# A two-block network on one core: a new opening stage, a joined mask and maximum, semaphores cleared without barriers, and weights loaded before their stage

## What was changed

- The opening loads the token tiles ahead of `w_ada`, sums all eight slabs in four lanes of one PSUM bank, and makes the columns by four transposes of one copied bank in place of 32 small products. The first two token tiles are turned before the sums. The rows for later are summed by sixteen products of 128 columns for each loaded unit, in place of four of 512 and a further product, and are stored from four partitions.
- The first slab of `w_in` is loaded within the opening, into the two slab places that are used first.
- `end_stage` with its barrier is gone: `retire` notes the semaphores, and GpSimd clears them inside a later stage.
- The recurrent branch loads the first two parts of `w_rnn_o` itself, and the waits for its last stores move to the end of `linear`. `linear` takes its first items by k and not by output.
- Filling products (`keep_running`) go from 15 to 5 in `linear` and from 14 to 6 in one output projection.
- In the attention the mask is as wide as the keys, and one `tensor_tensor_reduce` adds it and takes the maximum.

```diff
-    def end_stage(self):
-        self.nc.clear_and_free_semaphores(self.stage_sems)
+    def retire(self):
+        self.retired += self.stage_sems
         self.stage_sems, self.next_sems = self.next_sems, []
-        self.nc.all_engine_barrier()
+    def clear_retired(self):
+        if self.retired:
+            self.nc.clear_and_free_semaphores(self.retired)
+            self.retired = []
     def keep(self, name, shape, dt=F32):
         return self.ctx.enter_context(self.nc.sbuf_tensor(name, shape, dt))
...
-def opening(core, inp, tables, tiles, hT, mod_rows):
+def opening(core, inp, tables, tiles, hT, mod_rows, first_slab):
     nc = core.nc
     n = len(tiles)
-    RUN = 2 * D
-    BANKS = RUN // BANK
-    EARLY = 4
+    RUN = LANES * BANK
     w = inp["w_ada"][0].rearrange("(k p) n -> p k n", p=P)
...
-        unit = lambda u: slab[:, u].rearrange("p (l n) -> p l n", l=LANES)
-        row = lambda c: xt[0:1, c // 2, row_cols(c)]
+        unit = lambda u: slab[:, u].rearrange("p (k n) -> p k n", k=LANES)
+        lane = lambda l: slice(l * LANE, (l + 1) * LANE)
+        sums_of = lambda c: (ps_m, ps_r)[c % 2]
+        first_rows = lambda tile, c: tile[0:P:LANE, c]
+        first_slab.place(slab[:, 0:2].rearrange("p u n -> p (u n)"))
...
                 load_rows(0)
+                for i, (x_rows, _, _) in enumerate(tiles):
+                    sp.dma_start(xt[:, i], x_rows).then_inc(x_loaded[i], 16)
                 for k in range(KD):
                     sp.dma_start(slab[:, k], w[:, k, 0:RUN]).then_inc(w_loaded[k], 16)
-                for i, (rows, _, _) in enumerate(tiles):
-                    sp.dma_start(xt[:, i], rows).then_inc(x_loaded[i], 16)
                 load_rows(1)
+                sp.wait_ge(bias_cleared, 1)
+                for c in range(PARTS):
+                    sp.dma_start(first_rows(bias, c), inp["b_ada"][0, part_cols(c)].rearrange("(l n) -> l n", l=LANES)) \
+                        .then_inc(bias_loaded, 16)
                 for u in range(2 * PARTS):
-                    if u == 0:
-                        sp.wait_ge(half_streamed, 1)
-                    if u == LANES:
-                        sp.wait_ge(streamed, 1)
+                    sp.wait_ge(streamed, u + 1)
                     sp.dma_start(unit(u), w[:, u % 2 * LANES:(u % 2 + 1) * LANES, part_cols(u // 2)]).then_inc(u_loaded[u], 16)
-                for j, m in enumerate(FIRST_ROWS):
-                    sp.wait_ge(turned, j + 1)
-                    sp.dma_start(xt[0:1, j], inp["b_ada"][:, m * D:(m + 1) * D]).then_inc(bias_loaded, 16)
+                sp.wait_ge(u_used, 2)
+                first_slab.load(sp)
                 for c in range(PARTS):
                     sp.wait_ge(row_taken, c + 1)
-                    sp.dma_start(mod_rows[c // 2:c // 2 + 1, row_cols(c)], row(c)).then_inc(row_stored, 16)
+                    sp.dma_start(mod_rows[c // 2, row_cols(c)].rearrange("(l n) -> l n", l=LANES), first_rows(rows, c)) \
+                        .then_inc(row_stored, 16)
...
+                nc.gpsimd.memset(bias[:], 0.0).then_inc(bias_cleared, 1)
...
-                pe.wait_ge(made, 4)
-                turn_rows_of(0)
-                pe.wait_ge(c_ready, 2)
-                for k0 in range(0, KD, LANES):
-                    for k in range(k0, k0 + LANES):
-                        pe.wait_ge(w_loaded[k], 16)
-                    for b in range(BANKS):
-                        for k in range(k0, k0 + LANES):
-                            lane = slice(k % LANES * LANE, (k % LANES + 1) * LANE)
-                            last = nc.tensor.matmul(ps[lane, b], cs[:, k], slab[:, k, b * BANK:(b + 1) * BANK],
-                                                    start=(k0 == 0), stop=(k0 == KD - LANES))
-                    last.then_inc(half_streamed if k0 == 0 else streamed, 1)
-                pe.wait_ge(picked, 3)
-                for which in range(2):
-                    pe.wait_ge(sums_copied[which], BANKS // 2)
-                for f in range(2 * KD):
-                    last = nc.tensor.matmul(ps_c[:, 2 * f:2 * f + 2], sums[:, f * P:(f + 1) * P], pick[:],
-                                            start=True, stop=True)
-                last.then_inc(cols_done, 1)
-                def conditions(u):
-                    pe.wait_ge(u_loaded[u], 16)
-                    if u % 2 == 0 and u >= 2:
-                        pe.wait_ge(part_copied, u // 2)
-                    for l in range(LANES):
-                        last = nc.tensor.matmul(ps_m[l * LANE:(l + 1) * LANE, :], cs[:, u % 2 * LANES + l], unit(u)[:, l],
-                                                start=(u % 2 == 0), stop=(u % 2 == 1))
-                    last.then_inc(u_used, 1)
-                def sum_row(c):
-                    pe.wait_ge(part_copied, c + 1)
-                    if c >= 1:
-                        pe.wait_ge(row_taken, c)
-                    nc.tensor.matmul(ps_r[:], core.pick_wide[:], sums[:, c * BANK:(c + 1) * BANK], start=True, stop=True) \
-                        .then_inc(row_done, 1)
-                for i in range(n):
+                def turn_x(i):
                     pe.wait_ge(xn_ready, i + 1)
                     if i >= 2:
                         pe.wait_ge(half_a, i - 1)
...
                         last = nc.tensor.transpose(ps[:, i % 2 * 2 + k // 4, k % 4 * P:(k % 4 + 1) * P],
                                                    xt[:, i, k * P:(k + 1) * P], core.ident[:])
                     last.then_inc(turned, 1)
-                    if i >= 4 and i % 2 == 0:
-                        sum_row((i - 4) // 2)
-                    if 1 <= i <= 2 * PARTS:
-                        conditions(i - 1)
-                for c in range((n - 3) // 2, PARTS):
-                    sum_row(c)
+                def conditions(u):
+                    c, half = u // 2, u % 2
+                    pe.wait_ge(u_loaded[u], 16)
+                    if half == 0 and c >= 2:
+                        pe.wait_ge(row_taken, c - 1)
+                    for k in range(LANES):
+                        for l in range(LANES):
+                            last = nc.tensor.matmul(sums_of(c)[lane(l), 0:P], cs[:, half * LANES + k],
+                                                    unit(u)[:, k, l * P:(l + 1) * P],
+                                                    start=(half == 0 and k == 0), stop=(half == 1 and k == LANES - 1))
+                    last.then_inc(u_used, 1)
+                pe.wait_ge(made, 4)
+                turn_rows_of(0)
+                for i in range(2):
+                    turn_x(i)
+                pe.wait_ge(c_ready, 2)
+                for k in range(KD):
+                    pe.wait_ge(w_loaded[k], 16)
+                    for l in range(LANES):
+                        last = nc.tensor.matmul(ps_r[lane(l), :], cs[:, k], slab[:, k, l * BANK:(l + 1) * BANK],
+                                                start=(k == 0), stop=(k == KD - 1))
+                    last.then_inc(streamed, 1)
+                pe.wait_ge(sums_copied, 1)
+                for j in range(BANK // P):
+                    last = nc.tensor.transpose(ps_c[:, j * P:(j + 1) * P], sums[:, j * P:(j + 1) * P], core.ident[:])
+                last.then_inc(cols_done, 1)
+                for i in range(2, n):
+                    turn_x(i)
+                    conditions(i - 2)
                 turn_rows_of(1)
...
-                    if i == EARLY:
-                        act.wait_ge(streamed, 1)
-                        for b in range(0, BANKS, 2):
-                            nc.scalar.copy(sums[:, b * BANK:(b + 1) * BANK], ps[:, b]).then_inc(sums_copied[0], 1)
                 root(n - 1)
+                act.wait_ge(streamed, KD)
+                nc.scalar.copy(sums[:], ps_r[:]).then_inc(sums_copied, 1)
...
+                by_lane = lambda a: a.rearrange("p (l j) -> p l j", l=LANES)
+                turned_sums = ps_c[:].rearrange("p (j l r) -> p r l j", l=LANES, r=LANE)
                 for j in range(2):
-                    ch.mark(V.tensor_tensor(core.mods[:, j], ps_c[:, j:4 * KD:2], v1[:, at1["b_ada"]], ALU.add))
+                    ch.mark(V.tensor_tensor(by_lane(core.mods[:, j]), turned_sums[:, j], by_lane(v1[:, at1["b_ada"]]), ALU.add))
...
-                def take_sums(c):
+                def take_row(c):
                     dve.wait_ge(u_used, 2 * c + 2)
-                    V.tensor_copy(sums[:, c * BANK:(c + 1) * BANK], ps_m[:]).then_inc(part_copied, 1)
-                def take_row(c):
-                    dve.wait_ge(row_done, c + 1)
-                    dve.wait_ge(bias_loaded, 16 * EARLY_ROWS)
-                    V.tensor_tensor(row(c), ps_r[0:1, :], row(c), ALU.add).then_inc(row_taken, 1)
+                    dve.wait_ge(bias_loaded, 16 * PARTS)
+                    V.tensor_tensor(rows[:, c], sums_of(c)[:, 0:P], bias[:, c], ALU.add).then_inc(row_taken, 1)
                 for i in range(n):
```

(140 more changed lines are left out.)

17 lines of the change are left out of this document (8 added, 9 removed).

## What the kernel has to compute

```python
def first_block(x, c, ctx, c_ctx, w_ada, b_ada, ...):
    mod_lat = (silu(c) @ w_ada + b_ada)[:, None, :]
    mod_ctx = silu(c_ctx) @ w_ada + b_ada
    sh1, sc1, gt1, sh2, sc2, gt2 = split(mod_lat, 6)
    csh1, csc1, ... = split(mod_ctx, 6)
    h_lat = rms_norm(x, norm_mix_g) * (1 + sc1) + sh1      # 1024 tokens x 1024
    h_ctx = rms_norm(ctx, norm_mix_g) * (1 + csc1) + csh1  # 256 tokens x 1024
    y_lat = token_mixer(h_lat, h_ctx, ..., w_in, ...)      # starts with h @ w_in
    x = x + gt1 * y_lat
    x = x + gt2 * hier_moe(rms_norm(x, norm_ffn_g) * (1 + sc2) + sh2, ...)
    return rms_norm(x, final_norm_g)

def second_block(x, ...):
    u = rmsnorm(x, norm1_g); proj = u @ w_in
    branch_a = (rg_lru(conv(x_r)) * gelu(y_r)) @ w_rnn_o
    branch_b = mla_attention(...)       # causal, 8 heads, 1024 tokens
    x = x + (sigmoid(g_a) * branch_a + sigmoid(g_b) * branch_b) @ w_out
    return x + hier_moe_2(rmsnorm(x, norm2_g), ...)

def mla_attention(...):                 # the part that is touched
    for s0 in range(0, S, 128):
        s = q[s0:s0 + 128] @ k[:s0 + 128].T * scale
        mask = arange(s0 + 128)[None, :] <= (s0 + arange(128))[:, None]
        p = softmax(where(mask, s, -inf))
        o = p @ v[:s0 + 128]
```

## The kernel as it stood

| | |
|---|---|
| time, median of three runs | 3273.21 us (3271.75 to 3282.59) |
| the profiled execution's own time | 3278.94 us |
| its span | 3276.8 us |
| TensorE busy (PE) | 2915.8 us, 89% |
| VectorE busy (DVE) | 1279.0 us, 39% |
| ScalarE busy (ACT) | 816.6 us, 25% |
| GpSimd busy (POOL) | 306.9 us, 9% |
| mean rate of the memory over the span | 219 GB/s |

### Its profile

One profiled execution on the slowest core, in us unless ns is written; L12 is line 12 of the kernel. 1 busy time (PEld: TensorE's weight loads), 2 busy tenths in 40 slices (PEclk: granted clock), 3 DMA queues, 4 the chain that ended last, 5 costly groups with the idle time before them and its releaser, 6 DMA issues. The chain is left out here.

```text
span 3276.8 us, 42600 instructions
## 1 busy us (share of the span) xinstructions
PE 2915.8 (89%) x17186; PEld 1849.8 (56%) x17186; DVE 1279.0 (39%) x2472; ACT 816.6 (25%) x1395; POOL 306.9 (9%) x441
## 2 busy tenths in 40 slices
PE   5999989987989999997999998888999987877773
PEld 3788757756863333335877887544767873332231
DVE  5321168766651111116465212355674552111113
ACT  5220145544210000003355212233343210100000
POOL 0210000001010000002000000131001101111113
PEclk8999989978999999998999999999999998999887
DMA  7222199051469999998211212200004439999997
GB/s 280 60 81 71 54 365 400 5 180 45 158 253 374 411 411 414 408 404 284 93 39 52 89 66 93 80 15 7 1 1 174 165 141 407 420 420 421 417 415 306
DMA packets 204885, 694.49 MB, mean 212 GB/s; under 512 B 32003, under 2 KB 80054, under 8 KB 154790
## 3 DMA queue, kind: packets, MB, share of 16 engines
q1 hardware_dynamic: 164662, 587.48, 46.1%
q0 software_dynamic: 27520, 75.53, 6.1%
q10 hardware_dynamic: 12528, 29.01, 2.3%
HBM read 579.03 MB, written 138.07 MB: 219 GB/s over the span
## 5 line engine op out<-in xcount | busy, mean ns | idle before, releaser
L2915 PE MATMUL exp_ps_g<-exp_gu,exp_xT 128*64 128x512 f32 x992 | 253.4, 669 | 87.5 <-DMA exp_gu<-in_exp_w 81.3
L2553 PE MATMUL exp_ps_g<-exp_raw,exp_xT 128*32 128x512 f32 x2256 | 313.8, 593 | 0.0
L2915 PEld LDWEIGHTS exp_ps_g<-exp_gu,exp_xT 128*64 128x64 f32 x992 | 83.7, 154 | 237.5 <-issue 204.4
L737 PE MATMUL inproj_ps<-inproj_w_low,h1T_high 128*128 128x512 f32 (+1 forms) x448 | 177.9, 397 | 1.1 <-DVE inproj_w_low L441 1.1
L2553 PEld LDWEIGHTS exp_ps_g<-exp_raw,exp_xT 128*32 128x32 f32 x2256 | 87.3, 110 | 160.2 <-issue 160.2
L739 PE MATMUL inproj_ps<-inproj_w_high,h1T_high 128*128 128x512 f32 (+1 forms) x448 | 174.9, 390 | 0.0
L738 PE MATMUL inproj_ps<-inproj_w_high,h1T_low 128*128 128x512 f32 (+1 forms) x448 | 174.3, 389 | 0.0
L2553 PE MATMUL exp_ps_g<-exp_lent,exp_xT 128*32 128x512 f32 x816 | 168.4, 593 | 0.0
L2576 PE MATMUL exp_ps_y<-exp_raw,exp_hT 128*32 128x512 f32 x1152 | 158.8, 592 | 1.4 <-DVE exp_hT L2679 1.4
L2672 DVE TENSOR_TENSOR exp_h<-exp_sg,exp_ps_g 128x512 f32<-128x512 f32 x24 | 26.2, 1092 | 325.3 <-ACT exp_sg L2634 325.3
L3080 DVE TENSOR_TENSOR exp_h<-exp_sg,exp_ps_g 128x256 f32<-128x256 f32 x32 | 19.6, 612 | 334.8 <-ACT exp_sg L3009 334.8
(11 more groups left out here) (588 smaller groups left out, 6092.3 us busy)
## 6 DMA issues: line engine op xcount, KB each, us to landing
exp_gu<-in_exp_w SPq DMA_DIRECT2D x62, 2048.0 KB, 29.0
exp_dn<-in_exp_w SPq DMA_DIRECT2D x32, 2048.0 KB, 26.5
exp_raw<-in_expert_w_down SPq DMA_DIRECT2D x48, 1024.0 KB, 17.6
exp_raw<-in_expert_w_gate SPq DMA_DIRECT2D x47, 1024.0 KB, 16.3
exp_raw<-in_expert_w_up SPq DMA_DIRECT2D x47, 1024.0 KB, 15.9
scratch_y<-da_zero SPq DMA_DIRECT2D x1, 32768.0 KB, 149.2
scratch_y<-da_zero SPq DMA_DIRECT2D x1, 24576.0 KB, 67.6
exp_lent<-in_expert_w_gate SPq DMA_DIRECT2D x17, 1024.0 KB, 18.2
```

The source lines that it names most:

```text
L737: nc.tensor.matmul(dst, a_h, b_l, start=(k == 0), stop=False)
L2553: last = nc.tensor.matmul(ps_g[lane, z], xT[:, n % 2, k, lane], weights.ring(of_lane[l])[:, j * F:(j + 1) * F], start=(k == 0), stop=(k == ...
L2915: last = nc.tensor.matmul(ps_g[side(e)], xT[:, m.par, k, side(e)], gu[:, m.buf, :, e, k, :], start=(k == 0), stop=(k == KD - 1))
```

## Forecast, written ahead of the run

The prediction took the change to act at seams where TensorE waits and inside one stage TensorE already fills. Opening 9, recurrent output 7, other barriers and filling 5 and mask 2 sum to 23 us, so 3250 us, range 3238 to 3265.

## On the chip

Faster: a run takes 0.87% less time than it did.

The changed kernel takes 3248.7 us (median, 3244.26 to 3250.26) beside 3275.65 us for the kernel before on the same chip (3271.75 to 3282.59). The ratio is 0.9913, 95% interval 0.9892 to 0.9934, so it is 0.9% faster; the medians are 27.0 us apart. The span of the profiled execution fell from 3276.8 to 3246.3 us, by 30.5.

What follows compares the result with a forecast made beforehand.

Steps and rivals of the forecast that it cites:

- The opening: Opening up to the in-projection: earlier start 4 us, shorter run of tiles 6, early weights 5, 15 on paper, counted as 9.
- The discount: Opening: 15 us on paper counted as 9, because each unit's row sums take sixteen short products instead of four long ones.
- The recurrent branch's output: Start of the recurrent branch's output: weights in place, a third of the filling, no barrier, splitting still 3.5 us; 7 us gained.
- The other barriers and fillings: Two further barriers and eight filling products fewer at the other output projection: 5 us gained, an estimate.
- The mask: Attention: mask costs VectorE 0.29 us 64 times, TensorE waited only 20.4 us for the exponential; joining returns 2 us.
- The way to the other side: Attention and opening: joined instruction as slow as both old ones or worse, short products stretch the opening; 3285 us, slower 0.06.

## Afterwards

### Why the prediction was right

The prediction was 3250 us, 23 us faster; the kernel takes 3248.7 and is 27.0 us faster. No single seam made the gain. The main cause is that stages start sooner at the seams where TensorE had stood idle or waited, at the opening (8.1 us at the in-projection's first product) and at the recurrent branch's output (9.2 us at its first product), and that the second expert stage, bound by its transfers, lets nearly all of that through because its first load is asked for 30.6 us sooner: from that load to its last product it takes 536.7 us before and 537.5 after, with TensorE's products waiting 81 us for the transfers in both. With one part undone the traces show, at the place that it acts on, 7.9 us lost (opening), 4.9 (barriers), 4.0 (joined mask), 3.2 (early weights of the recurrent output) and 0.6 (filling products), 20.6 in all; the rest of the 27.0 us is read from rows of the two kernels, and was not undone alone. By the medians against the changed kernel the losses are 13.6, 4.6, 5.5, 4.7 and 0.7 us, but the level of the kernel before moved by 6 us between the rounds of runs, and measured against the one that ran beside each they come out 4.2 us larger each, and for the filling 1.8 smaller. In both counts the new opening is the largest and the filling nothing that stands out.

**The opening: 9 us forecast, 8.1 measured, by other parts.** The forecast had three parts on paper: the first evacuation 4 us sooner, a run of ten tiles 6 us shorter, weights 5 us sooner, and took off 6 for the short products. The first evacuation came 1.45 us sooner (43.46 for 44.91), and not by the new sums: the last slab, now behind the tokens, reached TensorE at 39.04, sums, copy, transposes and columns took 4.4 us from there, and the scale was ready 0.2 us sooner than before. What moved the evacuation is that the first tiles had been turned by then, where ScalarE had waited for that. The run of tiles was shorter by 5.9 us: before, VectorE spent 5.4 us on copies and sums of the rows for later and waited 2.1 for their bias, now 1.2 us in all. That is read from rows and was not undone alone. The discount was unfounded, as sixteen products of 128 columns took 1.08 us for a unit at the full clock, where four of 512 took 1.06 to 1.07. And the weights that lie ready gave 0.8 us, not 5: the first product waits 5.1 us behind the stage's start for the filling products instead of 6.0 for the weights. With 4 filling products in place of 12 it came 2.8 us sooner, but the half clock left 1.0 of them. That 9 and 8.1 lie so close is luck: two parts were put 2.5 and 4 us too high, and a discount of 6 us that did not exist made up for them. The opening's start also varies, by 2.7 us between traces with the same opening, so the 8.1 itself could have been up to 10.8.

**The recurrent branch's output: 7 us forecast, 9.2 measured.** The forecast named the weights, a third of the filling, and the barrier. With the weights asked for late again the first split product came 3.2 us later; with the barriers put back the first filling product came 1.3 us later and the last split product 2.4. The filling gave nothing here: with 15 products for 5 the first split product came 6.0 us behind the branch's last product instead of 5.8. The term left out was the wait for the branch's last store; the forecast put all of TensorE's 6.5 us there down to the barrier. Of these, 4.3 passed before the engines left the branch's stage, where ScalarE waited until its last store had landed, and 2.0 at the barrier with its clearing. In the changed kernel they left 2.0 us behind the last product, so deferring that wait gave 2.3 us. The new order of the first items, by k, lets the first product wait for the low part of one row block in place of two; by the rows of these low parts, which take 1.2 us each, an estimate of 1.2 us.

```profile
1980.28 2.36 DVE L441 TENSOR_TENSOR rnn_o_h_low<-hg,rnn_o_h_high 128x1024 fp32r<-128x1024 f32 x2 [0.25 <-ACT rnn_o_h_high L604]
```

```profile
1959.52 2.36 DVE L429 TENSOR_TENSOR rnn_o_h_low<-hg,rnn_o_h_high 128x1024 fp32r<-128x1024 f32 x2 [0.26 <-ACT rnn_o_h_high L620]
```

Before (first row) the first split product came at 1982.79, when both were done, and after (second row) at 1960.88, when one was. Weights, barrier, store and order are 3.2 + 2.0 + 2.3 + 1.2 = 8.7 us of the 9.2. The store and the order were not undone alone.

**The other barriers and fillings: 5 us forecast, about 4 kept.** The first output projection starts 4.2 us sooner behind the end of the stage ahead of it, and ends 2.9 us sooner, as its first products run partly at the half clock (granted 0.73 in their first 5.3 us). At the last seam the first expert product came 3.1 us sooner, measured from the product ahead of the routing, but that stage waits on its weights, whose first load came 1.2 us sooner; the rest was lost there (lead 32.5 us at its first product, 29.8 at its last).

**The mask: 2 us forecast, 4.0 to 5.7 measured.** This is the term that was mis-sized. The forecast took 20.4 us, in which TensorE waited for the exponential, as a ceiling of which little would come back, since TensorE is busy in most of the stage. The 20.4 us were not one engine's standing time: they add the waits of the weight loads (13.6 us) to those of the products (6.8 us), which overlap. After, these are 7.8 and 3.6 us, the stage took 218.1 us for 223.8, and with the two instructions put back alone the waits were those of before again and the stage took 222.1. Most of it is won in the last query tiles: there are few keys, and the chain from scores to maximum to exponential sets the pace. In the last 38 us of the units TensorE stood idle for 4.2 us, and with the two instructions put back for 7.2 of the last 39. The joined instruction takes 762 ns, the old maximum alone 758, plus 141 ns to read out the result; it saves 293 + 758 less 762 + 141, so 0.15 us for each of 64 units or 9.5 us of VectorE, of which the stage gave back about half.

**The way to the other side did not come.** It asked for a joined instruction as slow as both old ones; on 1024 keys it takes 1233 ns, where the maximum alone took 1226 (each the longest of its row). The Trainium skill, "VectorE: DVE Perf Modes", in the section on the TRN2 errata, gives (N + 151) / 0.96 ns for an fp32 tensor_tensor of N elements, so an estimate of 1224 ns for 1024; the joined instruction's 1233 ns agree, though the page has no row for this operation.

**Filling products.** Of TensorE's clock the runs show two levels, 1.2 and 2.4 GHz. In the changed kernel it was granted 0.50 of 2.4 GHz behind the 6.14 us that TensorE stood at the opening's end, and 1.00 later (the row is of that stretch; the share stands third from the end):

```profile
71.00:76.00 5.00, 5.00 (x23) 5.00 (x24) 3.96 (x4) 4.86 (x5) 0.00 (x0) 0.50 0.63 210
```

At the recurrent output 5 filling products end 1.78 us before the first split product, and the 7.1 us from there on were granted 0.77, the mean of both levels; with 15 products there was no pause and the clock stayed at 1.00. The Trainium skill, "TensorE: Matmul & The Clock Gate", says under "What's actually happening" that "the default state is throttled, and activity releases the throttle"; the traces agree, with 0.77 behind a pause of 1.78 us and 1.00 behind unbroken filling. So fewer filling products pay with slower products behind them. At the first output projection they bought an earlier start and 1.8 us of it were left at the last split product; at the recurrent output they bought 0.2 us and cost 1.2: 0.6 us net at the two places.

### What to carry to other kernels

Follow the lead point by point through two traces, and in a stage bound by transfers take it at the first load, not at the first product. When weights are loaded ahead, look at what then stands last before the first product: here it was the filling products, and cutting those mostly traded a wait for a slower clock. For a chain between engines count the wait that it causes in the tail of the stage, where units are short, and not the stage's busy share.

### What the hardware showed that was not expected

- The joined mask and maximum leaves two instructions in the trace, one of 289 to 1233 ns by width and one of 141 ns that reads the result; one call in the program is two instructions of VectorE.
- A barrier with the clearing of semaphores in front of it cost 1.2 to 1.3 us at each of two stage starts (TensorE's wait 2.1 to 3.3 and 2.3 to 3.6 us), far less than the 6.5 us that the profile of before puts down to the barrier's line at the recurrent output. The label names what came last: 4.3 us of it had passed before the engines reached the barrier, 2.3 of them in the wait for the last store.
- Thirty filling rows took 6.12 us ahead of the recurrent output before, where TensorE had stood 6.54 us, and 3.59 us when it had stood 2.29 us: what a filling costs depends on the pause ahead of it.

```profile
1974.72 6.12 PE L446 MATMUL rnn_o_ps<-ones,ident 128*128 128x128 f32 x30 [6.54 <-PEq L70]
```

```profile
1960.08 3.59 PE L434 MATMUL rnn_o_ps<-ones,ident 128*128 128x128 f32 x30 [2.29 <-PEq L3599]
```
